# Weights, memory keys and prompt memory in another layout in device memory, for a decoder layer on one core

## What was changed

`kernel()` lays out more of the inputs before the launch, as it did the key cache already. Each weight unit becomes one contiguous row of 16 KB per partition (8 or 11 KB for the units with fewer input channels); the 16 gate columns of `w_in` become an array of their own, and their tile shrinks from 128 output channels to 16; the memory keys come as (batch, channel, head, token), and the prompt memory as (channel, block, token). The transposes of both on TensorE and their copies go, the sample scores read the landed keys directly with 256 columns, the prompt memory lands in its final place once that is free, two ring slots change places, and the softmax of the prompt rows gets a new place in the order of ScalarE and VectorE.

```diff
-    p_min = Phase(plan, 1, [(2, 1)], 0, 0, (2,))
     p_mk = Phase(plan, 1, [two] * 2, 4, 4, (2, 0))
-    p_xq = Phase(plan, 1, [two] * 2, 4, 4, (1, 2))
+    p_xq = Phase(plan, 1, [two] * 2, 4, 4, (2, 1))
     p_xk = Phase(plan, 1, [(1, 1)] * 2, 0, 0, (0, 1))
     p_mv = Phase(plan, 1, [two] * 2, 4, 4, (2, 2))
     p_xv = Phase(plan, 1, [(1, 1)] * 2, 0, 0, (0, 1))
...
-        gate_src = raw[2][:, 0:KT * P].rearrange("p (k c) -> p k c", c=P)
+        gate_src = raw[2][:, 0:KT * 2 * H].rearrange("p (k c) -> p k c", c=2 * H)
...
+
+        def unit(name, n):
+
+            return a[name][ds(n, 1)].rearrange("a p c -> (a p) c")
...
             def full(ph, u):
-                return raw[ph.slot(u)][:].rearrange("p (k c) -> p k c", c=256)
-
-            load(p_gate, 0, 0, gate_src, w_in[:, :, W_IF:W_IF + P])
+                return raw[ph.slot(u)][:]
...
             def ml(i, first=False):
                 for u, part in enumerate((2, 0, 1, 3)):
-                    load(p_ml, i, u, full(p_ml, u), w_in[:, :, ds(i * 256 + part * H * DH, 256)])
+                    load(p_ml, i, u, full(p_ml, u), unit("w_in", i + part * 4))
...
-            mp = a["mem_prompt"].rearrange("b (t p) d -> (b t) p d", p=P)
-            load(p_min, 0, 0, raw[2][:, 0:D], mp[0])
-            sp.dma_start(raw[2][:, D:2 * D], mp[1]).then_inc(landed[2], 16)
+            sp.wait_ge(x_ulo, 4)
+            sp.dma_start(memT[:], a["mem_prompt"]).then_inc(mem_in, 16)
             with sp.Fori(1, 4) as i:
                 wo_loads(i)
             for ph, name in ((p_mk, "w_xk"), (p_xq, "w_xq")):
                 for u in range(2):
-                    load(ph, 0, u, full(ph, u), wt(name)[:, :, u * 256:u * 256 + 256])
-            for ph, name in ((p_xk, "cache_mem_k"), (p_xv, "cache_mem_v")):
-                for u in range(2):
-                    if ph is p_xv:
-                        load(p_mv, 0, u, full(p_mv, u), wt("w_xv")[:, :, u * 256:u * 256 + 256])
-                for u in range(2):
-                    load(ph, 0, u, raw[ph.slot(u)][:].rearrange("p (b c) -> p b c", c=XH * DH),
-                         a[name][0, 4 * u:4 * u + 4].rearrange("b (m p) h d -> p (b m) (h d)", p=P))
+                    load(ph, 0, u, full(ph, u), unit(name, u))
+            for u in range(2):
+                load(p_xk, 0, u, raw[p_xk.slot(u)][:].rearrange("p (b c) -> p b c", c=XH * MEM),
+                     a["cache_mem_k"][0, 4 * u:4 * u + 4].rearrange("b d h m -> d b (h m)"))
+                load(p_mv, 0, u, full(p_mv, u), unit("w_xv", u))
+            for u in range(2):
+                load(p_xv, 0, u, raw[p_xv.slot(u)][:].rearrange("p (b c) -> p b c", c=XH * DH),
+                     a["cache_mem_v"][0, 4 * u:4 * u + 4].rearrange("b (m p) h d -> p (b m) (h d)", p=P))
             for u in range(2):
                 load(p_xo, 0, u, raw[p_xo.slot(u)][:].rearrange("p (k c) -> p k c", c=1024), wt("w_xo")[:, :, u * 1024:(u + 1) * 1024])
...
-                    load(p_up[f], i, 0, full(p_up[f], 0), w_g[:, :, ds(i * 256 + f * FH * P, 256)])
-                    load(p_up[f], i, 1, full(p_up[f], 1), w_u[:, :, ds(i * 256 + f * FH * P, 256)])
+                    load(p_up[f], i, 0, full(p_up[f], 0), unit("w_ffn_gate", i + f * (FH // 2)))
+                    load(p_up[f], i, 1, full(p_up[f], 1), unit("w_ffn_up", i + f * (FH // 2)))
...
-                        k0 = f * FH + u * FU
-                        load(p_dn[f], i, u, full(p_dn[f], u)[:, 0:FU], w_d[:, k0:k0 + FU, ds(i * 256, 256)])
+                        load(p_dn[f], i, u, full(p_dn[f], u)[:, 0:FU * 256], unit("w_ffn_down", i * 4 + (2 * f + u)))
...
-            gp.wait_ge(tp_even, 5 + 4)
-            gp.wait_ge(tp_odd, 4 + 4)
+            gp.wait_ge(mem_in, 16)
...
-            for n in range(0, 16, 2):
-                act.wait_ge(d_tr, n + 1)
-                act.wait_ge(d_ss, n + 1)
-                a_copy(xKT[0][:], B[2 + n % 4][:].rearrange("p (h c) -> p h c", c=P)).then_inc(d_kta, 1)
-                if n == 2:
+            act.wait_ge(c_step, c_x)
+            for h in range(XH):
+                for r in range(2):
+                    last = nc.scalar.activation(xP[:, h, r, :], xP[:, h, r, :], ACT.Exp, bias=xmx[:, h, r:r + 1], accum_out=xsm[:, h, r:r + 1])
+                last.then_inc(c_exp, 1)
+                if h == 0:
                     tile_hi(p_mv, 2)
-                if 4 <= n < 12:
-                    h = n // 2 - 2
-                    act.wait_ge(c_step, c_x)
-                    for r in range(2):
-                        last = nc.scalar.activation(xP[:, h, r, :], xP[:, h, r, :], ACT.Exp, bias=xmx[:, h, r:r + 1], accum_out=xsm[:, h, r:r + 1])
-                    last.then_inc(c_exp, 1)
-            tile_hi(p_mv, 3)
             act.wait_ge(c_sstep, c_sx)
             for u in range(2):
                 last = nc.scalar.activation(xDP[:, u, :], xDP[:, u, :], ACT.Exp, bias=smx[:, u:u + 1], accum_out=ssm[:, u:u + 1])
             last.then_inc(c_sstep, 1)
-            for n in range(1, 16, 2):
-                dve.wait_ge(d_tr, n + 1)
-                dve.wait_ge(d_ss, n + 1)
-                nc.vector.tensor_copy(xKT[1][:], B[2 + n % 4][:].rearrange("p (h c) -> p h c", c=P)).then_inc(d_ktd, 1)
-                if n == 1:
-                    kv_evac(p_mv, mvT, 1)
-                if n >= 7 and n < 15:
-                    h = n // 2 - 3
-                    dve.wait_ge(c_exp, h + 1)
-                    dc.run(nc.vector.reciprocal(xsm[:, h, :], xsm[:, h, :]))
-                    dc.sync()
-                    last = nc.vector.tensor_tensor(xP[:, h, :, :], xP[:, h, :, :], xsm[:, h, :].unsqueeze(2).broadcast_to([P, 2, MEM]), ALU.mult)
-                    if h == XH - 1:
-                        last.then_inc(c_step, 1)
-                    else:
-                        dc.run(last)
+            kv_evac(p_mv, mvT, 1)
+
+            def p_norm(h):
+                dve.wait_ge(c_exp, h + 1)
+                dc.run(nc.vector.reciprocal(xsm[:, h, :], xsm[:, h, :]))
+                dc.sync()
+                last = nc.vector.tensor_tensor(xP[:, h, :, :], xP[:, h, :, :], xsm[:, h, :].unsqueeze(2).broadcast_to([P, 2, MEM]), ALU.mult)
+                if h == XH - 1:
+                    last.then_inc(c_step, 1)
+                else:
+                    dc.run(last)
+            p_norm(0)
+            p_norm(1)
             dve.wait_ge(c_sc, 1)
             dc.run(nc.vector.tensor_copy(xDP[:], B[6][:].rearrange("p (u c) -> p u c", c=MEM)))
             dc.sync()
...
             dc.sync()
             nc.vector.tensor_scalar(smx[:], smx[:], -1.0, None, ALU.mult).then_inc(c_sstep, 1)
             tile_lo(p_mv, 2)
+            p_norm(2)
             dve.wait_ge(c_sstep, c_sp)
             dc.run(nc.vector.reciprocal(ssm[:], ssm[:]))
             dc.sync()
             nc.vector.tensor_tensor(xDP[:], xDP[:], ssm[:].unsqueeze(2).broadcast_to([P, 2, MEM]), ALU.mult).then_inc(c_sstep, 1)
+            p_norm(3)
             tile_lo(p_mv, 3)
...
-            gate_out, ml_out = G[p_gate.bank(0)][:, 0:NT], G[p_ml.bank(0)][:, 0:NT]
-            gate_half, ml_half = p_gate.half(0), p_ml.half(0)
+            gate_out, ml_out = G[p_gate.bank(0)][0:2 * H, 0:NT], G[p_ml.bank(0)][:, 0:NT]
+            gate_wh, gate_wl = like(wh[p_gate.half(0)], gate_src), like(wl[p_gate.half(0)], gate_src)
+            ml_half = p_ml.half(0)
             for k in range(KT):
                 if k % 2 == 0:
                     pe.wait_ge(x0_lo, k // 2 + 1)
-                for out, half in ((gate_out, gate_half), (ml_out, ml_half)):
-                    mm(out, wh[half][:, k, :], xh[:, k, :], start=k == 0, stop=False)
-                    mm(out, wh[half][:, k, :], xl[:, k, :], start=False, stop=False)
+                for out, weights in ((gate_out, gate_wh), (ml_out, wh[ml_half])):
+                    mm(out, weights[:, k, :], xh[:, k, :], start=k == 0, stop=False)
+                    mm(out, weights[:, k, :], xl[:, k, :], start=False, stop=False)
             pe.wait_ge(slot_read[p_gate.slot(0)], 1)
             for k in range(KT):
-                last = mm(gate_out, wl[gate_half][:, k, :], xh[:, k, :], start=False, stop=k == KT - 1)
+                last = mm(gate_out, gate_wl[:, k, :], xh[:, k, :], start=False, stop=k == KT - 1)
...
-            def k_scores(ph, i, count, kts, base, src, score, between=None):
-
-
-                for n in range(17):
-                    if between and n in (4, 9):
-                        between[n // 9]()
-                    if n < 16:
-                        if n % 8 == 0:
-                            pe.wait_ge(landed[ph.slot(n // 8)], ph.landed(i, n // 8))
-                        for m in range(4):
-                            last = tr(B[2 + n % 4][:, m * P:(m + 1) * P], src(n, m))
-                        last.then_inc(d_tr, 1)
-                    if n:
-                        pe.wait_ge((d_kta, d_ktd)[(n - 1) % 2], base // 4 + (n - 1) // 2 + 1)
```

(117 more changed lines are left out.)

## What the kernel has to compute

```python
def memory_kv(mem, norm_mem, w_xk, w_xv):
    B, M, _ = mem.shape
    mn = rms_norm(mem, norm_mem)
    return ((mn @ w_xk).reshape(B, M, XATTN_HEADS, XATTN_DH),
            (mn @ w_xv).reshape(B, M, XATTN_HEADS, XATTN_DH))

def cross_attend(xn, mem_k, mem_v, w_xq, w_xo):
    B, T, _ = xn.shape
    q = (xn @ w_xq).reshape(B, T, XATTN_HEADS, XATTN_DH) * (XATTN_DH ** -0.5)
    s = jnp.einsum('bthd,bmhd->bhtm', q, mem_k).astype(jnp.float32)
    p = jax.nn.softmax(s, axis=-1).astype(mem_v.dtype)
    o = jnp.einsum('bhtm,bmhd->bthd', p, mem_v).reshape(B, T, XATTN_W).astype(xn.dtype)
    return o @ w_xo

def decoder_layer(x, pos, C0, n0, m0, past_k, past_v, mem_k, mem_v, W):
    xn = rms_norm(x, W['norm_mix'])
    q_m, k_m, v_m, o_m, if_pre, q_a, k_a, v_a, g_m, g_a = jnp.split(xn @ W['w_in'], IN_OFFSETS, axis=-1)
    ...   # h_m: mLSTM recurrence of 8 heads; h_a: MoBA attention over paged keys and values
    u = jax.nn.sigmoid(g_m) * (h_m @ W['w_proj_m']) + jax.nn.sigmoid(g_a) * (h_a @ W['w_proj_a'])
    x = x + u @ W['w_out']
    x = x + cross_attend(rms_norm(x, W['norm_xattn']), mem_k, mem_v, W['w_xq'], W['w_xo'])
    xf = rms_norm(x, W['norm_ffn'])
    x = x + (jax.nn.silu(xf @ W['w_ffn_gate']) * (xf @ W['w_ffn_up'])) @ W['w_ffn_down']
```

## Baseline

| | before |
|---|---|
| time, median of 3 | 2020.27 us |
| profiled execution | 2016.97 us, span 2015.3 us |
| TensorE busy | 1953.9 us (97%) |
| VectorE, ScalarE, GpSimd busy | 1179.4, 735.7, 182.2 us |
| chain that ended last, by engine | PE 89%, ACT 3%, DVE 2%, DMA 2%, POOL 2% |
| DMA packets | 305938, of them 279250 under 2 KB; 384.74 MB |
| hardware queue of the loads | 54.6% of 16 engines' span |
| a unit of `w_in`, of `w_ffn_gate`, 2048 KB: issue to landing | 8.6, 8.1 us (median) |

### One profiled run, no edit

How to read it: one execution, slowest core, us unless ns; L and a number is a source line. 1 busy time by engine, 2 the same in 40 slices (tenths; PEclk the granted TensorE clock), 3 DMA queues, 4 the chain that set the end, 5 groups by cost and what they waited for, 6 DMA issues and landing times.

```text
span 2015.3 us, 40235 instructions
## 1 busy us (share of the span) xinstructions
PE 1953.9 (97%) x16282; PEld 1886.1 (94%) x16282; DVE 1179.4 (59%) x1468; ACT 735.7 (37%) x879; POOL 182.2 (9%) x237
## 2 busy tenths in 40 slices
PE   6999999999999999999999899999999999999997
PEld 5988998999899998999997799999999999999996
DVE  6365566444665565665654776767544666666444
ACT  4343434344332233244443433333333333333333
POOL 4010011111000000006500600000000000000000
PEclk8999999999999999999999999999999999999998
DMA  8435536454888899775645444445455555554453
GB/s 275 137 115 170 169 110 198 148 179 154 310 295 292 288 360 365 243 257 164 204 162 183 162 146 161 161 161 164 144 172 167 185 167 167 166 162 153 155 161 104
DMA packets 305938, 384.74 MB, mean 191 GB/s; under 512 B 6194, under 2 KB 279250, under 8 KB 305058
## 3 DMA queue, kind: packets, MB, share of 16 engines
q1 hardware_dynamic: 300466, 365.36, 54.6%
q0 software_dynamic: 4896, 18.13, 3.0%
q10 hardware_dynamic: 496, 0.11, 0.0%
HBM read 370.70 MB, written 12.88 MB: 190 GB/s over the span
## 4 chain that ended last, share of the span: by engine, by line
PE 89%; ACT 3%; DVE 2%; DMA 2%; POOL 2%; issue 1%; ACTq 0%; DVEq 0%; SPq 0%; POOLq 0%
PE bank L2016 20%; PE bank L2024 20%; PE bank L2017 20%; PE bank L2028 7%; PE bank L2561 5%; PE bank L2560 5%; PE bank L2565 5%; PE bank L2032 2%; PE bank L2287 2%; PE bank L2291 2%; PE bank L2288 2%; ACT w_hi L759 1%; DMA raw<-w_in_dram 1%; DVE w_lo L1224 1%; POOL f_sum L722 1%
## 5 line engine op out<-in xcount | busy, mean ns | idle before, releaser
L1224 DVE TENSOR_TENSOR w_lo<-raw,w_hi 128x2048 fp32r<-128x2048 f32 (+2 forms) x281 | 599.3, 2134 | 465.1 <-ACT w_hi L759 455.7
L2016 PE MATMUL bank<-xn_hi,w_hi 128*128 128x288 f32 x3088 | 840.1, 299 | 11.2 <-DVE xn_lo L1728 5.6
L2017 PE MATMUL bank<-xn_lo,w_hi 128*128 128x288 f32 x3088 | 833.8, 297 | 0.0
L759 ACT ACTIVATE w_hi<-raw 128x2048 fp32r<-128x2048 f32 (+2 forms) x281 | 496.0, 1766 | 725.5 <-PE bank L2024 454.1
L2016 PEld LDWEIGHTS bank<-xn_hi,w_hi 128*128 128x128 f32 x3088 | 583.5, 189 | 22.7 <-issue 10.5
L2017 PEld LDWEIGHTS bank<-xn_lo,w_hi 128*128 128x128 f32 x3088 | 582.7, 189 | 0.1
L2024 PE MATMUL bank<-xn_hi,w_lo 128*128 128x288 f32 x3120 | 451.3, 297 | 4.8 <-DVE w_lo L1224 4.8
L2024 PEld LDWEIGHTS bank<-xn_hi,w_lo 128*128 128x128 f32 x3120 | 428.3, 190 | 5.6 <-DVE w_lo L1224 5.3
L2560 PE MATMUL bank<-f_hi,w_hi 128*128 128x288 f32 x704 | 191.4, 296 | 0.0
L2561 PE MATMUL bank<-f_lo,w_hi 128*128 128x288 f32 x704 | 190.9, 297 | 0.0
L2560 PEld LDWEIGHTS bank<-f_hi,w_hi 128*128 128x128 f32 x704 | 132.5, 188 | 0.1
(11 more groups left out here) (443 smaller groups left out, 1875.2 us busy)
## 6 DMA issues: line engine op xcount, KB each, us to landing
raw<-w_in_dram SPq DMA_DIRECT2D x44, 2048.0 KB, 8.6
raw<-w_ffn_gate_dram SPq DMA_DIRECT2D x22, 2048.0 KB, 8.1
raw<-w_ffn_up_dram SPq DMA_DIRECT2D x22, 2048.0 KB, 8.0
raw<-w_ffn_down_dram SPq DMA_DIRECT2D x32, 1408.0 KB, 6.5
raw<-cache_k_dram SPq DMA_DIRECT2D x64, 512.0 KB, 5.5
raw<-cache_v_dram SPq DMA_DIRECT2D x64, 512.0 KB, 6.3
raw<-w_out_dram SPq DMA_DIRECT2D x8, 2048.0 KB, 9.2
w_pm_raw<-w_proj_m_dram SPq DMA_DIRECT2D x8, 1024.0 KB, 7.0
```

The lines of the kernel that those rows point to most:

```text
L759: nc.scalar.activation(like(wh[ph.half(c)], src), src, ACT.Copy).then_inc(hi_ready, 1)
L1224: nc.vector.tensor_tensor(like(wl[ph.half(c)], src), src, like(wh[ph.half(c)], src).bitcast(F32), ALU.subtract).then_inc(slot_read[ph.slot ...
L2016: mm(out, wh[half][:, k, :], rh[:, k, 0:n], start=k == 0, stop=False)
L2017: mm(out, wh[half][:, k, :], rl[:, k, 0:n], start=False, stop=False)
```

## A guess before measuring

The prediction took TensorE, busy for 97% of the span, as the bound. Terms 3.8 + 10.6 + 4 + 3 + 2.3 = 23.7 us, less 1, took 2020.3 to about 1997.5 us, between 1989 and 2007.

## Measured

Run time went down by 1.6%.

The changed kernel takes 1988.92 us (median of 4 runs, 1986.64 to 1992.57) against 2021.58 us before, a ratio of 0.9842 with a 95% interval of 0.9819 to 0.9864: 32.7 us less. Timed a second time beside the kernel before it took 1988.23 us against 2017.77, a ratio of 0.985 (0.9836 to 0.9865), which is 30 us less. The profiled executions are 26 us apart (spans 2015.3 and 1989.1 us).

What follows compares the result with a forecast made beforehand.

Steps and rivals of the forecast that it cites:

- Key scores: Memory keys, first transpose to next projection: 16.3 us, new loop 3.7, gain 12.6, less 2 of new waiting: 10.6 us.
- The 2 us set aside for the softmax: Prompt softmax, now behind one projection tile alone instead of the transposes: 2 us of new waiting.
- Transposes of the prompt memory: Prompt memory on TensorE: two transpose groups of 1.91 us each go away, 3.8 us less.
- the neighbouring term: Prompt memory now loaded ahead of the second output-weight unit on the same queue: 1 us taken back.
- The wait for the value weights: New slot order frees the value weights' slot one unit earlier; TensorE's wait of 3.05 us vanishes: 3 us less.
- Loads on the path: First load of each later mLSTM group, three times 9.55 us: rows of 16 KB save 1.3 each, 4 us.
- Start: Split of the gate's weights on VectorE, 2.89 us: at an eighth of the width saves about 2.3 us.
- The last stage: Gate, up and down projections: weight loads stay hidden, so larger rows there buy nothing.
- The rival: Last 860 us: 2 MB units take 16 us instead of 8, about 2250 us in all; slower given 0.03.

Runs made afterwards that it cites:

- the second trace: The changed kernel, not altered, timed and traced again beside the kernel before: 1988.23 us against 2017.77, ratio 0.985; span of this trace 1986.6 us.

## Afterwards

### Why the prediction was right in its direction and its largest term, and too small

**The main cause.** The kernel is bound by TensorE, and the change takes transposes off it and ends two waits, nearly all between the attention and the feed-forward stage. Of the 26.2 and 28.7 us by which two traces of the changed kernel are shorter, 11.8 lie at the memory keys, 7.0 and 7.5 in the stretch with the prompt memory, and 6.0 in the stretch with the wait for the value weights. The largest part is the memory keys: laid out with the channel first they need no transposes, and the stretch from the first key instruction to the next projection tile falls from 16.3 us (1070.25 to 1086.54) to 3.95 (1055.69 to 1059.64). With the keys' layout alone the kernel took 2002.74 us against 2017.77, about half of the whole gain of 30 to 33 us. In the changed kernel, putting the prompt memory's old load and transposes back cost some 8.9 us by the times (5.1 to 5.6 in the traces), and putting the query weights back in their old slots some 4.6 us (3.1 in traces at the same mean granted clock; the intervals of these times overlap). The weights' layout alone, in the kernel before, was worth 0.6 to 4.4 us.

**Forecast and measured.** The forecast was 22.7 us less (1997.5 us, 1989 to 2007); measured were 32.7 us (1988.92 us), at the low end of that range, and 30 (1988.23 us, just below it) in a second comparison. That the sum came this near is in part luck: its term for the loads was some 3 us too high and its term for the wait for the value weights 3 us too low, and the two cancel.

**Key scores: right, a little low.** The price of the new loop was read from the paged values, 64 instructions of 256 columns in 3.64 us; it took 3.66. The 2 us set aside for the softmax were not spent: TensorE waited 0.17 us for a low part, and the softmax transposes began as soon as the tile before them ended. So the part gave 11.8 us in the traces instead of 10.6.

**Transposes of the prompt memory: right as far as they go; the sign of the neighbouring term was wrong.** Two groups of 1.91 us went, as forecast. The forecast then took 1 us back because the prompt memory is now loaded ahead of the second output-weight unit. But it stood at that place of the queue before, too; what changed is that its load now waits until its final place is free. The old load was in the way: it ran beside the reload of the residual stream, whose last piece of 288 KB then took 7.25 us, and TensorE waited 2.3 us for a low part that stood behind it in VectorE's order. The 16 matmuls behind that wait took 3.88 us at a granted clock of 0.56 instead of 2.29. With the old load put back alone, 7.25 us and a wait of 2.33 us came back; in the changed kernel that piece takes 3.1 us and the wait is gone, but TensorE waits 1.65 us at the next tile, for an addition on VectorE. From the low part of the first tile there to the memory projection it is 97.2 us (893.54 to 990.69) instead of 103.4 (895.99 to 999.36): 3.8 us of transposes, 2.3 of the wait and 1.6 of the clock, less 1.65, make an estimated 6.1 of the 6.2. The step that failed was to judge a moved load by what it now stands in front of, and not by what it stood beside before.

**The wait for the value weights: the mechanism was right, the size half.** The forecast took the idle time, 3.05 us. The rows show more: during the tile behind the wait the granted clock was 0.64 on average, between its levels of 1.2 and 2.4 GHz, and the tile took 8.50 us (1052.54 to 1061.04) where it takes 5.75 at full clock (1040.65 to 1046.40). So the wait cost 5.8 us. The Trainium skill, "TensorE: Matmul & The Clock Gate", section "Part 1: The HAM clock gate", says that "the default state is throttled, and activity releases the throttle". This trace agrees, with 0.64 behind the wait and 1.00 at the same place without it. With the old slots put back in the changed kernel the wait was 1.70 us, the clock stayed at 1.00, and the tile took 5.86. With the weights' layout alone the wait was 1.92 us, and the tile took 7.35 us at 0.77.

**Loads on the path: too high.** The forecast gave 4 us, 1.3 each, to longer rows in the three mLSTM loads that the chain shows; no row stood behind the 1.3, and the 9.55 us of the first load were taken for all three. They went from 9.55, 8.51 and 8.28 us to 8.71, 8.48 and 8.44, 0.7 us in all, and to 8.39, 8.18 and 8.05 in the second trace, 1.7 in all. The median for a 2 MB unit of `w_in` is 8.5 us in rows of 16 KB; with the weights put back into rows of 1 KB in the changed kernel it is 8.4. The packets fell to a sixth, and the time of these loads hardly followed. The Trainium skill, "DMA: Bandwidth & Descriptors", section "Specifications", puts the smallest transfer for full rate at 512 B. These traces agree only in part: 2 MB units land nearly alike in rows of 1 KB and 16 KB, but units of 1408 KB take 6.5 us in rows of 1 KB and 5.9 or 6.0 in rows of 11 KB. The place where a shorter load pays is the value weights, while TensorE still waits for them: 9.44 us before, 8.31 with the weights' layout alone, 8.09 with the old slots in the changed kernel, and there the wait shrank with it, from 3.05 to 1.92 and 1.70 us.

**Start: right.** The gate's split fell from 2.89 to 1.03 us of VectorE, 1.9 us where the forecast had 2.3. The stretch from the first gate matmul to the transposes of the gates fell from 20.5 us (25.93 to 46.42) to 18.5 (25.85 to 44.36); it is 18.5 to 19.8 us in the five traces with the narrow gate tile and 20.5 to 22.5 in the three with the wide one. Up to the paged scores the scatter between traces hides it.

**The last stage: right.** From the softmax transposes to the end it is 922.9 us before and 923.2 after; longer rows neither help nor hurt where the loads are hidden. The rival, that they might land so slowly that TensorE starves, did not come.

**What stays open.** The weights' layout is worth 2 us alone (0.6 to 4.4), though its one trace is 1.0 us longer than that of the kernel before. In the changed kernel it is worth perhaps 5 us by two comparisons whose intervals overlap, and 0.6 us by two traces with the same mean granted clock (spans of 1987.2 and 1986.6 us). And what decides whether the clock falls behind a short wait was not settled: it fell behind one of 1.92 us and not behind one of 2.02.

### What to carry to other kernels

For a wait of the engine that sets the end, count its idle time and the slower clock of the work behind it: compare the tile after the wait with the same tile elsewhere. When a load moves, look at what ran beside it at its old place, for a transfer that is on the path may have been slowed by it; and look for the next wait, for a part of the one that ends may only move (2.3 us became 1.65 here). A layout that saves transposes on the bound engine pays by the rows of those transposes, while longer rows pay only where something waits for the load and it does land sooner.

### What the runs showed of the hardware that was not expected

Sixteen times longer rows hardly shortened the median landing of a 2 MB load (8.0 to 8.5 us in five kernels, 8.4 to 8.6 in the three with rows of 1 KB), though the queue's share of the 16 engines' time fell from 54.6% to 49.7%; a load of 1408 KB fell from 6.5 to 5.9 or 6.0 us. A load of 288 KB took 7.25 us beside a load of 2 MB, and 3.1 us without it.

Waits of TensorE of 3.05 and 3.65 us before a tile were followed by a tile of 8.5 us at about two thirds of the full clock, one of 1.92 us by a tile of 7.35 us at 0.77, and one of 1.70 us by a tile of 5.86 at full clock. At another place the 16 matmuls behind a wait of 2.32 us took 3.88 us at 0.56, and those behind one of 2.02 us took 2.38 us at full clock. And the scatter between runs of one kernel, 2014.6 to 2021.5 us, goes with the mean granted clock, 0.989 to 0.984.
